# Recurrent decoder trunk on 8 cores: output norm of the heads by Sqrt and reciprocal, weight splits started one to three units ahead, last weight unit in two transfers

**Profiler page.** One profiled execution on the slowest core, in us unless ns is written; L12 is line 12 of the kernel. 1 busy time (PEld: TensorE's weight loads), 2 busy tenths in 40 slices (PEclk: granted clock), 3 DMA queues, 4 the chain that ended last, 5 costly groups with the idle time before them and its releaser, 6 DMA issues.

```text
span 873.3 us, 12682 instructions; the slowest of 8 cores (864.6 to 873.3 us)
## 1 busy us (share of the span) xinstructions
PE 792.5 (91%) x5256; PEld 477.6 (55%) x5256; DVE 375.1 (43%) x721; ACT 258.1 (30%) x385; POOL 151.6 (17%) x280
## 2 busy tenths in 40 slices
PE   3599999899799999969999999998999999998975
PEld 2157763574465565347676665674557665664321
DVE  1933221453746729257465422441257423553201
ACT  3433111012221212035344444342245324442010
POOL 3164420209695500020000010000000000100000
PEclk9799999999889999989999999998999999999999
DMA  8999999999999999999999999998899999999896
GB/s 266 340 343 338 340 337 340 341 341 335 339 311 338 344 345 335 336 342 341 343 329 342 339 340 331 349 339 294 275 331 329 345 340 335 330 346 349 260 328 240
DMA packets 41432, 287.42 MB, mean 329 GB/s; under 512 B 4984, under 2 KB 5304, under 8 KB 7456
## 3 DMA queue, kind: packets, MB, share of 16 engines
q1 hardware_dynamic: 38592, 277.40, 93.5%
q0 software_dynamic: 2496, 8.96, 3.3%
q10 hardware_dynamic: 288, 0.26, 0.1%
HBM read 283.62 MB, written 2.98 MB: 328 GB/s over the span
## 4 chain that ended last, share of the span: by engine, by line
PE 66%; DMA 24%; DVE 4%; ACT 3%; issue 2%; SPq 0%; DVEq 0%; ACTq 0%
PE ps L1579 62%; DMA raw<-in_w 20%; DMA raw<-in_w_core 3%; DMA out_gla_p<-g_v 1%; ACT w_hi L816 1%; DVE raw_lo L1115 1%; PE ps L1798 1%; DVE a_t L1109 1%; PE ps L1728 1%; PE ps L1902 1%; PE ps L1705 1%; ACT L1035 0%; DVE a_cis L1121 0%; ACT a_wb L816 0%; DVE a_h L1112 0%
## 5 line engine op out<-in xcount | busy, mean ns | idle before, releaser
L1579 PE MATMUL ps<-raw,h_own 128*36 128x512 f32 (+1 forms) x1152 | 260.7, 592 | 11.3 <-DMA raw<-in_w 5.6
L1115 DVE TENSOR_TENSOR raw_lo<-raw,w_hi 128x1024 fp32r<-128x1024 f32 x88 | 107.2, 1259 | 195.5 <-ACT w_hi L816 195.4
L1579 PE MATMUL ps<-h_hi,w_hi 128*128 128x260 f32 x704 | 179.8, 294 | 8.0 <-ACT w_hi L816 7.8
L1579 PE MATMUL ps<-h_lo,w_hi 128*128 128x260 f32 x704 | 174.6, 287 | 0.0
L1579 PEld LDWEIGHTS ps<-h_hi,w_hi 128*128 128x128 f32 x704 | 136.0, 193 | 34.8 <-issue 34.6
L1579 PEld LDWEIGHTS ps<-raw,h_own 128*36 128x36 f32 x1152 | 63.3, 114 | 155.4 <-issue 134.8
L1579 PEld LDWEIGHTS ps<-h_lo,w_hi 128*128 128x128 f32 x704 | 136.0, 193 | 0.2
L816 ACT ACTIVATE w_hi<-raw 128x1024 fp32r<-128x1024 f32 x88 | 88.0, 1049 | 126.2 <-DMA raw<-in_w 124.7
L1579 PE MATMUL ps<-h_hi,raw_lo 128*128 128x260 f32 x704 | 92.6, 284 | 2.0 <-DVE raw_lo L1115 2.0
L1579 PEld LDWEIGHTS ps<-h_hi,raw_lo 128*128 128x128 f32 x704 | 88.1, 189 | 2.7 <-DVE raw_lo L1115 2.5
L1579 PE MATMUL ps<-raw,shelf 128*64 128x512 f32 x256 | 61.6, 620 | 1.3 <-issue 1.3
(11 more groups left out here) (344 smaller groups left out, 824.3 us busy)
## 6 DMA issues: line engine op xcount, KB each, us to landing
raw<-in_w SPq DMA_DIRECT2D x220, 1024.0 KB, 15.3
raw<-in_w_core SPq DMA_DIRECT2D x42, 1024.0 KB, 19.2
late<-in_x SPq DMA_DIRECT2D x4, 520.0 KB, 8.8
mem<-in_mem POOLq DMA_DIRECT2D x2, 1024.0 KB, 18.0
a_lam<-in_d_w POOLq DMA_DIRECT2D x1, 1024.0 KB, 11.4
gates<-in_a_c POOLq DMA_DIRECT2D x1, 512.0 KB, 10.6
gates<-in_a_b POOLq DMA_DIRECT2D x1, 512.0 KB, 10.6
late<-in_gla POOLq DMA_DIRECT2D x1, 512.0 KB, 9.9
```

What stands on the lines that cost most here:

```text
L1115: return dve.tensor_tensor(out, a, b, ALU.subtract)
L1579: return pe.matmul(out, a, b, start=start, stop=stop)
```

**Starting point.**

| | us |
|---|---|
| time before, median of 2 runs | 871.98 (871.91 to 872.05) |
| the profiled execution's own time | 875.38 |
| its span, slowest core (7) | 873.3 |
| spans of the 8 cores | 864.6 to 873.3 |
| busy: TensorE matmul | 792.5 (91%) |
| busy: weight load, VectorE, ScalarE, GpSimd | 477.6, 375.1, 258.1, 151.6 |
| moved by DMA | 287.42 MB, mean 329 GB/s |
| chain that ended last | PE 66%, DMA 24%, DVE 4%, ACT 3%, issue 2% |

**Task.**

```python
def rmsnorm(x, g):
    xf = x.astype(F32)
    y = xf * lax.rsqrt(jnp.mean(xf * xf, axis=-1, keepdims=True) + EPS)
    return (y * g.astype(F32)).astype(x.dtype)
...
h = rmsnorm(x, norm_pre[l])
p = split_cols(h @ w_in[l])
...
    o = rmsnorm(o, g_norm).reshape(n, t, BRANCH_W)      # hgrn2_branch, gla_branch
...
pb = jnp.einsum("ntcw,cwd->ntcd", branches, w_branch[l])
gate = jax.nn.sigmoid(h @ w_merge[l]).reshape(n, t, N_BRANCH, D_MODEL)
merged = jnp.einsum("ntcd,ntcd->ntd", gate, pb)
x = x + rmsnorm(merged @ w_out[l], norm_post[l])
```

**Patch.** The step `o` of the heads computes the root (Sqrt) on ScalarE and its reciprocal on VectorE, where it computed exp(-0.5 ln(x)) on ScalarE; a Sqrt of a constant stands at the head of the step, ahead of its waits. The number of units by which a split stands ahead of its unit was 3 for all 44 past units, and is now 1, 2 or 3 by a list. The last weight unit comes in two transfers of half a megabyte, the second with a semaphore of its own, which TensorE waits for ahead of the last k tile. The sum of the two columns of squares at the end is done by TensorE, which adds two matmuls up, where VectorE added and TensorE made one.

```diff
--- before.py
+++ after.py
@@ -45,7 +45,10 @@
 UNIT = 2048
 SLOTS = 8
 SCRATCH = 4096
-AHEAD = 3
+AHEAD = (
+    1, 1, 2, 1, 1, 1, 1, 1, 1, 3, 1, 1, 1, 1, 1, 3, 2, 2, 1, 1, 2, 2,
+    2, 2, 3, 2, 2, 1, 1, 1, 1, 1, 3, 3, 3, 2, 3, 3, 3, 3, 3, 2, 2, 2,
+)
 N_GATES = 6
 GAP = 3
 TD = GAP + SEQ + GAP + NT
@@ -296,11 +299,12 @@
 
 
 SPLIT = [u for u, (kind, _, _, _) in enumerate(STREAM) if kind == "past"]
+assert len(SPLIT) == len(AHEAD)
 SPLIT_NO = {u: m for m, u in enumerate(SPLIT)}
 _units = [n for n, item in enumerate(SCHEDULE) if item[0] == "unit"]
 SPLIT_AT = {}
 for _m, _u in enumerate(SPLIT):
-    SPLIT_AT.setdefault(max(_units[max(0, _u - AHEAD)], _units[SPLIT[_m - 1]] + 1 if _m else 0), []).append(_u)
+    SPLIT_AT.setdefault(max(_units[max(0, _u - AHEAD[_m])], _units[SPLIT[_m - 1]] + 1 if _m else 0), []).append(_u)
 
 
 END, OWN_TURN, PAST_TURN, TURN = {}, {}, {}, {}
@@ -635,7 +639,12 @@
             for u, (kind, name, part, parts) in enumerate(STREAM):
                 if u >= SLOTS:
                     sp.wait_ge(units_done, u - SLOTS + 1)
-                sp.dma_start(raw[:, u % SLOTS], t[SOURCE[u][0]][SOURCE[u][1]]).then_inc(landed[u % SLOTS], 16)
+                if u < N_UNITS - 1:
+                    sp.dma_start(raw[:, u % SLOTS], t[SOURCE[u][0]][SOURCE[u][1]]).then_inc(landed[u % SLOTS], 16)
+            u, cut = N_UNITS - 1, UNIT // 2
+            source = t[SOURCE[u][0]][SOURCE[u][1]]
+            sp.dma_start(raw[:, u % SLOTS, 0:cut], source[:, 0:cut]).then_inc(landed[u % SLOTS], 16)
+            sp.dma_start(raw[:, u % SLOTS, cut:UNIT], source[:, cut:UNIT]).then_inc(S("last_landed"), 16)
             for p in range(2):
                 sp.wait_ge(S("y_ready"), p + 1)
                 sp.dma_start(t["out_y"][:, p], y[:, p]).then_inc(S("y_stored"), 16)
@@ -1028,12 +1037,12 @@
                         wait_side(act, item, b)
                         f(g_S[:, (b - 5) * n:(b - 4) * n, 0:nv * P], ps[:, b].rearrange("p (a c) -> p a c", a=n), ACT.Copy, side_free[b])
                 elif step == "o":
+                    act.activation(small[:, 22:23], eps[:], ACT.Sqrt)
                     wait_side(act, item, 7)
                     act.wait_ge(S("h_att"), 2 * bt + 2)
                     f(squares(nv), ps[:, 7, 0:2 * nv * P].rearrange("p (a c) -> p a c", a=2), ACT.Square, "h_sq")
                     act.wait_ge(S("h_ss"), bt + 1)
-                    link(act.activation(small[:, 12:14], small[:, 10:12], ACT.Ln, scale=1.0 / (nv * P), bias=eps[:]))
-                    f(small[:, 14:16], small[:, 12:14], ACT.Exp, "h_rstd", scale=-0.5)
+                    f(small[:, 12:14], small[:, 10:12], ACT.Sqrt, "h_sd", scale=1.0 / (nv * P), bias=eps[:])
 
             def begin():
                 act.wait_ge(S("constants"), 2)
@@ -1505,7 +1514,8 @@
                 elif step == "o":
                     dve.wait_ge(S("h_sq"), bt + 1)
                     sg(dve.tensor_reduce(small[:, 10:12], squares(nv), AX.X, ALU.add), "h_ss")
-                    dve.wait_ge(S("h_rstd"), bt + 1)
+                    dve.wait_ge(S("h_sd"), bt + 1)
+                    link(dve.reciprocal(small[:, 14:16], small[:, 12:14]))
                     sg(mul(g_o[:, 0:2 * nv * P].rearrange("p (a c) -> p a c", a=2), ps[:, 7, 0:2 * nv * P].rearrange("p (a c) -> p a c", a=2),
                            small[:, 14:16].unsqueeze(2).to_broadcast([P, 2, nv * P])), side_free[7])
                 elif step in ("up0", "up1"):
@@ -1536,8 +1546,6 @@
                 dve.wait_ge(S("state_stored1"), 48)
                 for p in range(2):
                     dve.wait_ge(S("o_squared"), p + 1)
-                    if p:
-                        sg(add(small[:, 18:19], small[:, 16:17], small[:, 17:18]), "o_total")
                     sg(mul(y[:, p], own_bank(f"out{p}"), gain_rows[:, p]), "o_gained")
                 dve.wait_ge(S("o_sd"), 1)
                 dve.wait_ge(S("o_gained"), 2)
@@ -1613,6 +1621,8 @@
                 w = raw[:, slot].rearrange("p (k j c) -> p k j c", k=n, j=2)
                 for k in range(n):
                     kt = part * n + k
+                    if name == "out1" and kt == KT - 1:
+                        pe.wait_ge(S("last_landed"), 16)
                     for j in range(2):
                         ins = mm(own_bank(name)[ROWS * j:ROWS * j + rows.shape[2], 0:width], rows[:, kt], w[:, k, j], kt == 0, kt == parts * n - 1)
                 return ins
@@ -1916,8 +1926,10 @@
 
             def end():
                 claim(("end",))
-                pe.wait_ge(S("o_total"), 1)
-                mm(ps[:, 7, 0:1], same, small[:, 18:19]).then_inc(side_done[7], 1)
+                for p in range(2):
+                    pe.wait_ge(S("o_squared"), p + 1)
+                    ins = mm(ps[:, 7, 0:1], same, small[:, 16 + p:17 + p], p == 0, p == 1)
+                ins.then_inc(side_done[7], 1)
 
             state = {"u": 0}
             for item in SCHEDULE:
```

**Predicted.** The prediction took the weight stream to bound the kernel, with DMA engines fully busy from 820 us. Its terms 2.5 + 1.5 + 1.0 + 0.3 = 5.3 us took 871.98 to 866.7 us, range 862.5 to 871.5.

**After the run.** Change in run time: +0.84%.

The changed kernel takes 879.73 us (median of 11 runs, 877.46 to 891.46), the kernel before 873.1 us (median of 10, 871.44 to 876.95). The ratio is 1.0084, 95% interval 1.0061 to 1.0106: slower by 0.8%, some 7 us. The profiled execution took 877.98 us; its cores' spans are 869.6 to 875.8 us.

What follows compares the result with a forecast made beforehand.

Steps and rivals of the forecast that it cites:

- Elsewhere the DMA engines are full and the new places give nothing: Split places other than those near 600 us: DMA engines already full, so moving these splits was counted as no gain.
- The rule that the prediction began with: Before 820 us, a TensorE stall costs time only where it leaves slots full and DMA engines idle; about 10.6 us recoverable.
- The way to the other side: Splits started one unit ahead not ready for TensorE: some 1.3 us each, seven waits, ending at 876 us; no own chance.
- The keys: Splits near 600 us, one unit ahead: the 3.6 us TensorE lost to late key copies shrinks; 1.5 us counted.
- The norm: Step `o` of the heads: root's table loaded ahead, reciprocal replaces second activation; at most 4.0 us saved, 2.5 us counted.
- The end: After the last landing: half of TensorE's 1.94 us goes, 1.0 us, plus VectorE's add of two columns, about 0.3 us.

**Why the prediction was wrong.**

The main cause: the new list moved splits of past units later, and four of them (ck2, unit 82 near 295 us, and bi3, bi5 and bi6 between 670 and 770 us) behind steps in the programs of VectorE and ScalarE that took so long that TensorE came to units whose split weights weren't there. With the new list alone, norm and end as before, the kernel took 1.0148 of its time (1.0085 to 1.0211), and its cores had spans of 878.1 instead of 869.7 us (here and below the mean over cores whose mean granted clock was above 0.966). With these four splits put back to three units ahead in the changed kernel the spans were 865.0 us, shorter than in the kernel before.

- "Elsewhere the DMA engines are full and the new places give nothing" is the step that failed. Its sum asked of each new place only what it could give, not what it could cost. The rule that the prediction began with, that a stall costs where it leaves the DMA engines idle, held; but the stalls that the new places made emptied engines that had been full. A DMA share of 1.00 before does not survive a new stall: TensorE waited 8.4 us for `raw_lo` at ck2, and the share of 300 to 360 us fell from 1.00 to 0.91, 5.4 us of transfers. TensorE was back at its old place some 120 us later, mostly because the new place of another split (dx2, unit 110) took a wait of 5.1 us away, but the lost transfers did not come back: with bi3, bi5 and bi6 already put back, putting ck2 back too brought the spans from 868.9 to 865.0 us, 3.9 us. And from 660 to 840 us the DMA engines of core 5 were idle for 6.6 us (shares of 0.99, 0.98 and 0.92 in three stretches of 60 us), with bi3, bi5 and bi6 put back not at all.
- The prediction counted in units how far ahead a split starts, and didn't look at what stands between its old and its new place in each engine's program. For ck2 that was 13 us of VectorE's work on the S5 sums; for bi3 the step `gate3` with a table load on ScalarE, which on core 5 put the split 2 us later (669.35 against 667.33 us) although TensorE there was 2.4 us ahead of its old place. TensorE's waits at bi3, bi5 and bi6 cost 4.0, 2.6 and 2.3 us of its progress, at bi3 partly as the granted clock fell behind the wait: after 2.4 us of waiting the matmuls of 0.28 us took 0.42. With these three put back the spans were 868.9 us, where the changed kernel had 873.4 in another series of runs.
- The way to the other side that the prediction named, a split started one unit ahead that isn't ready when TensorE comes, was the one that happened. It was priced at 1.3 us each, for which the prediction gave no row, seven times, at a net 876 us; the true price depends on what the engine has in front of the split. It was 8.4 us of waiting at one unit alone, and the whole list, with what it gives already in it, made the spans 8.4 us longer. The three splits at the gate steps were not even one unit ahead, but two.
- The keys: the prediction said that with the splits near 600 us one unit ahead TensorE would no longer wait for the copies of the keys. That was right, and at the unit near 605 us worth more than the 1.5 us counted: 4.3 us. But ten units later TensorE lost 5.3 us (3.5 in the kernel with the list alone, 0.5 with all splits three ahead), as it came early to the update of the states, while ScalarE and VectorE sat in the split of a unit that had not landed. In the changed kernel, core 5, ScalarE, VectorE and TensorE in turn:

```profile
628.18 2.00 ACT L825 ACTIVATE w_hi<-raw 128x1024 fp32r<-128x1024 f32 x2 [2.98 <-DMA raw<-in_w]
```
```profile
629.27 2.36 DVE L1124 TENSOR_TENSOR raw_lo<-raw,w_hi 128x1024 fp32r<-128x1024 f32 x2 [2.31 <-ACT w_hi L825]
...
632.34 0.86 DVE L1130 SCALAR_TENSOR_TENSOR late<-late,g_eb,ps 128x256 f32<-128x256 f32 x2
```
```profile
633.35 1.86 PE L1587 MATMUL ps<-g_own 32*128 32x256 f32 x8 [2.81 <-DVE late L1130]
```

  That split was still three units ahead: removing a wait in front of it only moved the wait behind it.
- The norm: the prediction said that with the root's table loaded ahead TensorE would no longer wait for the scaled outputs. That was right. The 4.0 us of waiting are gone, and TensorE is earlier by 1.1 us in the first batch and 3.5 us in the third, there also as the granted clock no longer falls (1.00 over 780 to 840 us of core 5, 0.94 before). Core 5 in the third batch, after: the load stands ahead of the step, root and reciprocal are short.

```profile
796.90 1.28 ACT L1040 ACT_TABLE_LOAD   x1
...
806.74 0.29 ACT L825 ACTIVATE small<-small,eps 128x2 f32<-128x2 f32 x1 [0.49 <-DVE small L1516]
807.06 0.17 DVE L1518 RECIPROCAL small<-small 128x2 f32<-128x2 f32 x1 [0.36 <-ACT small L825]
```

  Of the 4.6 us little reaches the end: with all splits three ahead again, norm and end together made the spans 2.4 us shorter (867.3 against 869.7), where 2.5 + 1.3 = 3.8 was counted, and in time no difference that could be told from none (0.9965, 0.9894 to 1.0035). The change keeps the number of table loads about the same (30 against 31) and takes them off the path. The Trainium skill (ScalarE: Activation LUTs, section Table sets: the hidden batching unit) says that ln and then exp take one load, as one set has both. Here it took two, 1.28 us each, in each of the three steps `o` of the kernel before, and the measurement decides.
- The end: nearly right in size, 1.0 us where 1.3 was counted. On core 5, from the landing of the last transfer to the first final operation the kernel before took 869.34 - 865.45 = 3.9 us, the changed one, whose last half lands at 868.94, 2.9 us:

```profile
868.94 0.29 PEld L1587 LDWEIGHTS ps<-raw,late 128*64 128x64 f32 x4 [0.57 <-DMA raw<-in_w]
...
871.88 1.42 DVE L1130 SCALAR_TENSOR_TENSOR late<-late,small 128x512 f32<-128x512 f32 x2
```

  How the 1.0 us divides between the halved transfer and the add that TensorE took over was not run, and neither was the norm without the end.

What stays open: which of the other shortened splits help and which hurt (with the four put back 21 stay moved, and the spans were 865.0 us, 2.3 us less than with all at three), and why the slowest core lost some 7 us where the mean span grew by 3.7 (873.4 against 869.7). That mean fits what the profiles show, 4.7 us lost by the time TensorE comes to unit 245 and 1.0 us won back at the end; but the changed kernel's own runs were in another series than those of the experiments.

**What to carry to other kernels.**

A knob in "units ahead" is not a distance in time: before moving work later in an in-order engine, list what stands between the old place and the new one and compare its length with the slack that the consumer leaves; here 13 us stood there, and the consumer waited 8.4. A stall in a stretch that is bound by transfers is not free because the consumer catches up; look at whether the transfer engines ran dry. And when a wait is removed, look at the next thing of the same engine that waits for a landing, as the time saved may be handed to it.

**What the hardware showed that was not expected.**

TensorE's granted clock fell around a wait of only 2.4 us (at bi3) and made it dearer: the same kind of matmul went from 0.28 to 0.42 us (starts 0.12 to 0.21 us apart), and the wait cost 4.0 us of progress. The starts are then nearly twice as far apart, as the lower of the clock's two levels, 1.2 against 2.4 GHz, would have it. The length of the wait alone does not decide: behind one of 2.64 us at bi5, on the same core, the matmuls stayed at 0.28 us. At unit 82 a wait of 8.4 us cost 10.3; the granted clock over 240 to 300 us was 0.94 there, and 1.00 in the kernel before.
